# Expert slots put ahead of and behind each stage's own work, and state products moved behind value rows, in a fused decoder step

## The chip, the cores and the metric

The kernel runs on one core of a Trainium2 chip. The metric is the device time of the core in microseconds, from runs of the same program; a profile of one execution stands beside it.

## The reference

One step of a one-layer hybrid decoder, 1024 prompt tokens and 8 sampled tokens, model width 1024, all float32:

```
n  = rmsnorm(x);  qa, ka, va, qb, fb, ib, gb, ga, gbr = split(n @ w_in)
oa = rmsnorm(diff_attn(qa, ka, va)) * subln       # 4 heads, two softmax maps, causal;
                                                  # sampled tokens: 512 cached positions, 4 pages each
S  = exp(logf) * S + k^T v;  o = q S              # hgrn: 4 heads, 128x128 state, chunks of 64
ob = rmsnorm(o) * silu(gb)
h  = x + (sigmoid(ga) * (oa @ w_branch_a) + sigmoid(gbr) * (ob @ w_branch_b)) @ w_out
# PEER: 16384 experts; per token 8 heads choose 16 each = 128 experts
s1, s2 = top16 of the two half-key scores; idx, w = top16 of their sums, softmax
h += sum over the 128 chosen: w * gelu(n2 . expert_u[idx]) * expert_v[idx]
y  = rmsnorm(h)
```

## The kernel before, in words

The tokens are nine tiles of 128 (the last holds the 8 sampled tokens), in three groups: a (tiles 0, 1), b (2 to 4) and c (5 to 8, with the sampled one). For each group the program runs the stages `project`, `attend_prompt`, `hgrn`, (`attend_sample`, in c only), `hgrn_out`, `merge` and `route`. Then come `spread` and `dense`, which compute the experts of the tokens that aren't gathered, by multiplying with the whole expert tables. Every stage is a block with one instruction list for each engine and ends in `Stage.end()` (L160), a barrier of all engines. POOL's part of it waits until POOL's own transfers are done.

The experts of tiles 0 to 4 are gathered: 5 x 128 = 640 "expert slots". A slot is one expert for each of a tile's 128 tokens. `Side` issues it on three engines, in program order between the instructions of the stage that runs:

- `pool`: an indirect gather (L1565) of 128 rows of 8 KB (both halves of an expert) into one of 8 ring places, once the sum that used the place before is done. It runs up to 6 slots (ring 8 less LAG 2) ahead of the slots that are due.
- `dve`: the dot product (L1644) of slot b, then the sum (L1608) of slot b - 2.
- `act`: GELU of the dot (L1584) and the product with the slot's weight (L1586).

`side.dve(done, total)` issues all slots that are due at that point: `due` is `begun + share * done // total`, where `share` is the number of slots that `SHARES` gives the stage. A call with (1, 1) issues the rest. Group a has no side work (`Nothing`). `route` and `spread` have a share of 0 before. In most stages POOL has nothing of its own and does `side.pool(1, 1)`. In `attend_sample` POOL also gathers the cached key and value pages, 16 rows n in a ring of 6 (NRING), and calls `side.pool(n, 16)` between them.

The points the change touches:

- `attend_prompt`: ACT's exps and DVE's row maxima (L644, L647) go unit by unit with PE's scores; the last of DVE is L679, then PE turns the result (L579) and ACT copies it.
- `hgrn`: gates on ACT, then a chunk loop; `hgrn_out`: squares and norms on DVE, gate on ACT, PE transposes (L1281), ACT copies (L1252) that are saved (`obt_scratch`); the third copy waits for the first save.
- `attend_sample`: DVE multiplies cached keys (L1138); PE turns the scores (L1067), does the 32 state products (L1074), then the products with the maps (L1079, L1081), for which DVE prepares `pr` up to L1171, then the value rows (L1088), one for each of the 8 sequences, each when its rows have landed; DVE L1182 follows the last.
- `merge`: PE L1391 with weights `in_wb`, `in_wa`; DVE's first own work is L1452, its last L1473.
- `route`: DVE's first own work is L1826, its last L1930. `spread`: DVE's last is L2139. `dense`: PE L2206 and L2215.

## Time and profile before

| | us |
|---|---|
| median of 3 runs | 3865.19 |
| the runs | 3855.45, 3865.19, 4173.94 |
| the profiled execution | 3850.09 (span 3848.4) |

The lengths of the stages that have side work in the changed kernel, read as windows between the stages' barriers (us):

| stage | group b | group c |
|---|---|---|
| project | 203.3 | 225.3 |
| attend_prompt | 96.0 | 129.4 |
| hgrn | 77.5 | 77.5 |
| attend_sample | | 164.5 |
| hgrn_out | 28.7 | 39.6 |
| merge | 227.8 | 250.9 |
| route | 139.2 | 151.3 |
| spread | | 188.6 |
| dense | | 1353.8 |

The stages ahead of them, normalise and those of group a, take 487.7 us together. In the views PE is TensorE's matmuls, PEld its weight loads, DVE VectorE, ACT ScalarE, POOL GpSimd, SP SyncE; L1608 is line 1608 of the kernel. PEclk is the clock granted to TensorE as a share of 2.4 GHz, DMA the mean busy share of the 16 DMA engines. In a timeline a bracket behind a row tells how long the engine was idle before and what ended the wait.

### The profile page before, as it was taken

The numbers are of one execution on the slowest core, as the hardware profiler recorded it, in microseconds if no ns is written. First come the engines' busy times: TensorE is split into PE (matmuls) and PEld (weight loads), VectorE is DVE, ScalarE is ACT, GpSimd is POOL, SyncE is SP. The second block draws the span as 40 slices with busy tenths as digits, with TensorE's granted clock in tenths as the row PEclk, the third lists the DMA queues.
The fourth block names the chain that finished last, engine by engine and source line by source line (L and its number), as shares of the span: only waits on it lengthen the run. The fifth ranks groups of instructions, "written<-read, shape, count | busy, mean of one in ns | idle before, by whom it ended". The sixth has DMA issues, their size and how long they took to land. (4 is left out here: it accounts for less than half of the span.)

```text
span 3848.4 us, 30261 instructions
## 1 busy us (share of the span) xinstructions
PE 2857.7 (74%) x9486; PEld 1603.9 (42%) x9486; DVE 2471.6 (64%) x5235; ACT 927.3 (24%) x2189; POOL 1009.0 (26%) x746
## 2 busy tenths in 40 slices
PE   6749378525962794445399508699999999999998
PEld 5436344323531442322154306545555555555554
DVE  2231746774859666877267589766666666676666
ACT  1220111632311114611132115411112111121111
POOL 0000024122420342235233100033333333333332
PEclk9769689667986897766699758899999999999999
DMA  6234299556970896546689405499999999999996
GB/s 215 74 112 142 72 380 379 178 198 245 405 299 18 344 371 223 206 178 212 231 332 376 145 14 204 173 408 405 396 390 398 405 414 394 397 399 395 399 403 252
DMA packets 249838, 1075.90 MB, mean 280 GB/s; under 512 B 25336, under 2 KB 87800, under 8 KB 162240
## 3 DMA queue, kind: packets, MB, share of 16 engines
q0 software_dynamic: 99872, 704.82, 46.7%
q1 hardware_dynamic: 149808, 369.17, 25.5%
q8 instruction: 76, 1.25, 0.1%
q14 instruction: 82, 0.67, 0.1%
HBM read 1008.35 MB, written 65.55 MB: 279 GB/s over the span
## 5 line engine op out<-in xcount | busy, mean ns | idle before, releaser
L1565 POOL DMA_INDIRECT arena<-in_experts,arena x640 | 918.1, 1434 | 2020.6 <-DVE arena L1608 2001.8
L1608 DVE SCALAR_TENSOR_TENSOR arena<-arena 128x1024 f32<-128x1024 f32 x640 | 819.1, 1280 | 103.9 <-ACT arena L1586 103.7
L1644 DVE CUSTOM_DVE_ANT_0 arena<-arena 128x1024 f32<-128x1024 f32 x640 | 780.6, 1220 | 74.7 <-DMA arena<-in_experts,arena 61.7
L2206 PE MATMUL d_s_ps<-arena 128*128 128x384 f32 x2048 | 686.9, 487 | 22.2 <-DMA arena<-in_ut 22.2
L2215 PE MATMUL d_acc<-arena 128*128 128x512 f32 x1536 | 679.4, 592 | 0.0
L2206 PEld LDWEIGHTS d_s_ps<-arena 128*128 128x128 f32 x2048 | 386.9, 189 | 328.0 <-issue 80.1
L2215 PEld LDWEIGHTS d_acc<-arena 128*128 128x128 f32 x1536 | 291.2, 190 | 341.3 <-issue 307.2
L1584 ACT ACTIVATE arena<-arena 128x1 f32<-128x1 f32 x640 | 129.2, 202 | 971.0 <-DVE arena L1644 970.4
L2259 DVE TENSOR_TENSOR arena<-arena 128x384 f32<-128x384 f32 x128 | 71.7, 560 | 443.9 <-ACT arena L2237 431.6
L1586 ACT ACTIVATE arena<-arena 128x1 f32<-128x1 f32 x640 | 188.4, 294 | 20.7
L2237 ACT ACTIVATE arena<-d_s_ps 128x384 f32<-128x384 f32 x128 | 63.0, 492 | 441.1 <-PE d_s_ps L2206 441.1
L476 PE MATMUL ptc<-arena 128*128 128x392 f32 x256 | 88.6, 505 | 91.2 <-DMA arena<-in_w_t 86.2
L476 PE MATMUL ptb<-arena 128*128 128x384 f32 x256 | 90.3, 512 | 78.1 <-DMA arena<-in_w_t 67.0
L2033 PE MATMUL w_w_ps<-arena 128*128 128x128 f32 x768 | 112.0, 312 | 32.3 <-DVE arena L2110 30.0
L1540 POOL DMA_DIRECT2D arena<-records_scratch x5 | 3.0, 606 | 480.1 <-POOLq L161 480.1
L2033 PEld LDWEIGHTS w_w_ps<-arena 128*128 128x128 f32 x768 | 107.8, 217 | 41.1 <-DVE arena L2110 35.9
L2063 ACT COPY arena<-w_w_ps 128x512 f32<-128x512 f32 x96 | 96.3, 1060 | 92.3 <-PE w_w_ps L2033 92.3
L1391 PE MATMUL c_m_ps<-arena 128*128 128x392 f32 x256 | 90.2, 507 | 28.5 <-DMA arena<-in_wb 28.5
L1391 PE MATMUL b_m_ps<-arena 128*128 128x384 f32 x256 | 89.5, 505 | 29.0 <-DMA arena<-in_wb 29.0
L476 PEld LDWEIGHTS ptc<-arena 128*128 128x128 f32 x256 | 49.3, 194 | 130.2 <-issue 88.9
L2114 DVE TENSOR_SCALAR arena<-iota,arena 128x128 f32<-128x128 f32 x384 | 100.4, 342 | 0.0
L476 PEld LDWEIGHTS ptb<-arena 128*128 128x128 f32 x256 | 50.3, 199 | 117.6 <-issue 72.6
(446 smaller groups left out, 3290.3 us busy)
## 6 DMA issues: line engine op xcount, KB each, us to landing
arena<-in_ut SPq DMA_DIRECT2D x128, 512.0 KB, 13.0
arena<-in_vd SPq DMA_DIRECT2D x128, 512.0 KB, 10.2
arena<-in_w_t SPq DMA_DIRECT2D x96, 512.0 KB, 8.0
wd_scratch<-arena SPq DMA_DIRECT2D x12, 2048.0 KB, 7.0
arena<-wd_scratch SPq DMA_DIRECT2D x16, 1536.0 KB, 29.4
arena<-in_w_n SPq DMA_DIRECT2D x9, 2048.0 KB, 7.8
arena<-in_w_out SPq DMA_DIRECT2D x24, 512.0 KB, 8.4
arena<-in_w_query SPq DMA_DIRECT2D x24, 512.0 KB, 3.5
```

What stands on the lines that cost most here:

```text
L476: last = nc.tensor.matmul(pt[u][s][:, 0:n], wt[k % NW][:, d, :], xnt[:, d, a:a + n], start=(d == 0), stop=(d == KD - 1))
L1391: nc.tensor.matmul(g_ps[q % 2][x][:, 0:n], wg[u][x][:, d, :], xnt[:, d, t0:t0 + n], start=(d == 0), stop=(d == KD - 1))
L1565: pool.indirect_dma_start(out=c["ring"][:, s0 % RING, :], out_offset=None, in_=self.io["experts"], in_offset=bass.IndirectOffsetOnAxis(ap= ...
L1584: act.activation(c["dots"][:, r], c["dots"][:, r], ACT.Gelu).then_inc(self.gel_ready, 1)
L1586: act.activation(c["coef"][:, r], c["dots"][:, r], ACT.Copy, scale=self.entry(i)["w"][:, s0:s0 + 1]).then_inc(self.coef_ready, 1)
L1608: dve.scalar_tensor_tensor(out=h, in0=c["ring"][:, r, D:2 * D], scalar=c["coef"][:, r:r + 1], in1=h, op0=ALU.mult, op1=ALU.add).then_inc(s ...
L1644: dve.tensor_tensor_reduce(out=u, in0=u, in1=self.entry(i)["n2"], scale=1.0, scalar=0.0, op0=ALU.mult, op1=ALU.add, accum_out=c["dots"][:, ...
L2033: last = nc.tensor.matmul(w_ps[f % NW][:, k % 4, :], e1[n % 2][:, k, :], e2[n % 2][:, k, :], start=True, stop=True)
L2063: nc.scalar.copy(out[q % 2][:, :, k:k + 4].rearrange("p e t -> p t e"), w_ps[f % NW][:]).then_inc(four_taken, 1)
L2114: v.tensor_scalar(e2[n % 2][:, k, :], iota[:], slots[:, 2, at], slots[:, 0, at], ALU.is_equal, ALU.mult).then_inc(hot_ready, 1)
L2206: last = nc.tensor.matmul(s_ps[j % 2][:, 0:DN], us[j % NU][:, k, :], n2t[:, :, k, :], start=(k == 0), stop=(k == KD - 1))
L2215: last = nc.tensor.matmul(acc[x][:, n * 512:(n + 1) * 512], a[j % 3][:, x * P:(x + 1) * P], vs[j % NV][:, n * 512:(n + 1) * 512], start=(j ...
```

## The change

`side.act`, `side.dve` and `side.pool` are also called with `HEAD = (0, 1)` before a stage's first instruction and with `TAIL = (2, 1)` behind its last one. `SHARES` has two more numbers for each stage, the head and the tail. `due` gives the head at once, spreads `share - head - tail` over the stage's own calls, and gives the tail only to `TAIL`. In `merge` the last call (steps, steps) becomes `TAIL`; in `hgrn_out` the call (1, 2) goes and the head takes its place; in `attend_sample` the calls inside the loops go, the head stands behind the first step of each engine's list, the call (1, 1) on DVE stands ahead of its wait for the state products, and PE does these products (`states`) between value row 5 and 6 instead of before the map products. POOL's single call becomes `TAIL`, in `spread` with `HEAD` first.

Slots by stage, before to after, with head/inner/tail of after:

| stage | group b | group c |
|---|---|---|
| project | 46 to 40 (0/40/0) | 58 to 50 (0/50/0) |
| attend_prompt | 14 to 16 (3/10/3) | 20 to 22 (3/16/3) |
| hgrn | 12 to 14 (3/8/3) | 12 to 14 (3/8/3) |
| attend_sample | | 12 to 14 (3/8/3) |
| hgrn_out | 4 to 8 (4/0/4) | 6 to 9 (4/1/4) |
| merge | 54 to 44 (5/35/4) | 54 to 44 (5/35/4) |
| route | 0 to 7 (5/0/2) | 0 to 8 (6/0/2) |
| spread | | 0 to 6 (2/0/4) |
| dense | | 348 to 344 (6/338/0) |

The diff, cut to its core (the same calls of HEAD and TAIL stand in the other stages):

```diff
@@ -57,6 +57,8 @@
+HEAD, TAIL = (0, 1), (2, 1)
@@ -454,14 +456,15 @@
                 side.act(N_COLS + n + 1, total)
+            side.act(*TAIL)
         def _(dve):
-            side.dve(1, 1)
+            side.dve(*TAIL)
         def _(pool):
-            side.pool(1, 1)
+            side.pool(*TAIL)
@@ -620,6 +623,7 @@
+            side.act(*HEAD)
             exps(0)
@@ -688,10 +694,11 @@
             post(NG - 1)
+            side.dve(*TAIL)
         def _(pool):
-            side.pool(1, 1)
+            side.pool(*TAIL)
@@ -815,12 +823,14 @@
                 side.act(4 + i + 1, steps)
+            side.act(*TAIL)
+            side.dve(*HEAD)
             for b in range(2):
@@ -884,6 +894,7 @@
                 side.dve(4 + i + 1, steps)
+            side.dve(*TAIL)
             dve.wait_ge(state_ready, updates(NC))
@@ -1044,11 +1055,23 @@
-                side.pool(n, 2 * NS)
-            side.pool(1, 1)
+                if n == 0:
+                    side.pool(*HEAD)
+                elif n == NS + NRING - 1:
+                    side.pool(1, 1)
+            side.pool(*TAIL)
         def _(pe):
+            def states():
+                pe.wait_ge(qz_ready, NS)
+                pe.wait_ge(new_ready, NS)
+                for h in range(H):
+                    for b in range(NS):
+                        last = nc.tensor.matmul(so_ps[:, h, :], q_z[:, h, b, :], s0[:, b, h, :],
+                                                start=(b == 0), stop=(b == NS - 1))
+                last.then_inc(so_done, 1)
@@ -1067,13 +1090,6 @@
             last.then_inc(s_turned, 1)
-            pe.wait_ge(qz_ready, NS)
-            pe.wait_ge(new_ready, NS)
-            for h in range(H):
-                for b in range(NS):
-                    last = nc.tensor.matmul(so_ps[:, h, :], q_z[:, h, b, :], s0[:, b, h, :],
-                                            start=(b == 0), stop=(b == NS - 1))
-            last.then_inc(so_done, 1)
             pe.wait_ge(pr_ready, 1)
@@ -1089,6 +1105,8 @@
                 last.then_inc(v_used, 1)
+                if b == NRING - 1:
+                    states()
             pe.wait_ge(osel_ready, 1)
@@ -1108,7 +1126,8 @@
                 nc.scalar.copy(v_sb[:], v_ps[:]).then_inc(v_copied, 1)
-                side.act(b + 1, 2 * NS)
+                if b == 0:
+                    side.act(*HEAD)
             act.wait_ge(neg_ready, 1)
@@ -1118,6 +1137,7 @@
                                  ACT.Copy, scale=c["subln"][:, 0:1]).then_inc(oat_stored, 1)
+            side.act(*TAIL)
@@ -1130,6 +1150,7 @@
                 v.tensor_scalar(q_z[:, :, b, b], q_s[:, :, b], HG_SCALE, None, ALU.mult).then_inc(qz_ready, 1)
+            side.dve(*HEAD)
             for b in range(NS):
@@ -1157,7 +1178,6 @@
                 v.tensor_tensor(s0[:, b], s0[:, b], kv[:], ALU.add).then_inc(new_ready, 1)
-                side.dve(b + 1, 2 * NS)
             dve.wait_ge(ring_free, NS)
@@ -1175,9 +1195,9 @@
                 last.then_inc(wz_ready, 1) if b == NS - 1 else link(last)
+            side.dve(1, 1)
             dve.wait_ge(so_done, 1)
             link(v.tensor_copy(o_all[0:NS, len(g.tiles) - 1], so_ps[:]))
-            side.dve(1, 1)
             dve.wait_ge(v_used, NS)
@@ -1189,6 +1209,7 @@
             v.tensor_tensor(o_sb[:], o_sb[:], bcast(o_ss[:], [NS, H, DV], 2), ALU.mult).then_inc(on_ready, 1)
+            side.dve(*TAIL)
@@ -1235,13 +1256,13 @@
         def _(pool):
-            side.pool(1, 1)
+            side.pool(*TAIL)
         def _(act):
+            side.act(*HEAD)
             act.wait_ge(gate_landed, 16 * (1 + g.sampled))
             nc.scalar.activation(flat(gate), flat(gate), ACT.Silu).then_inc(silu_done, 1)
-            side.act(1, 2)
             act.wait_ge(ms_ready, 1)
@@ -1251,6 +1272,7 @@
                                      scale=c["gnorm"][:, 0:1]).then_inc(stored, 1)
+            side.act(*TAIL)
@@ -1258,7 +1280,7 @@
                 v.memset(gate[:, NG - 1], 0.0).then_inc(tail_clear, 1)
-            side.dve(1, 2)
+            side.dve(*HEAD)
             link(v.tensor_tensor(flat(squares), flat(o_all), flat(o_all), ALU.mult))
@@ -1270,6 +1292,7 @@
             side.dve(1, 1)
+            side.dve(*TAIL)
@@ -1438,12 +1462,13 @@
             turned(*tiles[NG - 1])
-            side.act(steps, steps)
+            side.act(*TAIL)
             v = nc.vector
+            side.dve(*HEAD)
             for k in range(KD):
@@ -1472,11 +1497,11 @@
                                        in1=norm2[0:R, :], op0=ALU.mult, op1=ALU.mult).then_inc(n2_ready, 1)
-            side.dve(steps, steps)
+            side.dve(*TAIL)
         def _(pool):
-            side.pool(1, 1)
+            side.pool(*TAIL)
@@ -1510,22 +1535,26 @@
         self.at = {"dve": 0, "act": 0, "pool": 0}
-        self.begun = self.given = self.share = self.open = 0
+        self.begun = self.given = self.share = self.open = self.head = self.tail = 0
         self.asked = self.stored = 0
-        share, self.open, self.last = SHARES[g.name, build]
+        share, self.open, self.last, self.head, self.tail = SHARES[g.name, build]
         self.begun = self.given
         self.share = self.given - self.begun
+        assert self.head + self.tail <= self.share or self.last
     def due(self, done, total):
-        if self.last and done == total:
+        if self.last and done >= total:
             return self.end
-        return self.begun + self.share * done // total
+        if done > total:
+            return self.given
+        return self.begun + self.head + (self.share - self.head - self.tail) * done // total
@@ -1567,7 +1596,7 @@
         self.at["pool"] = max(self.at["pool"], to)
-        if self.last and done == total and not self.closed["pool"]:
+        if self.last and done >= total and not self.closed["pool"]:
             self.closed["pool"] = True
@@ -1807,10 +1837,11 @@
                 side.act(HP + 4 * n + 4, steps)
+            side.act(*TAIL)
         def _(pool):
-            side.pool(1, 1)
+            side.pool(*TAIL)
@@ -2073,9 +2107,11 @@
             nc.scalar.activation(sm[:, 1:2], sm[:, 1:2], ACT.Sqrt).then_inc(rms_ready, 1)
+            side.act(*TAIL)
         def _(pool):
+            side.pool(*HEAD)
             pool.wait_ge(idx_ready, 1)
@@ -2084,7 +2120,7 @@
                 ).then_inc(ring_landed[b % NRING], 16)
-            side.pool(1, 1)
+            side.pool(*TAIL)
@@ -2345,12 +2385,16 @@
-SHARES = {("b_", project): (46, 2, False), ("b_", attend_prompt): (14, 2, False), ("b_", hgrn): (12, 2, False),
-          ("b_", hgrn_out): (4, 2, False), ("b_", merge): (54, 2, False), ("b_", route): (0, 2, False),
-          ("c_", project): (58, 5, False), ("c_", attend_prompt): (20, 5, False),
-          ("c_", attend_sample): (12, 5, False), ("c_", hgrn): (12, 5, False), ("c_", hgrn_out): (6, 5, False),
-          ("c_", merge): (54, 5, False), ("c_", route): (0, 5, False), ("c_", spread): (0, 5, False),
-          ("c_", dense): (640, 5, True)}
+SHARES = {("b_", project): (40, 2, False, 0, 0), ("b_", attend_prompt): (16, 2, False, 3, 3),
+          ("b_", hgrn): (14, 2, False, 3, 3), ("b_", hgrn_out): (8, 2, False, 4, 4),
+          ("b_", merge): (44, 2, False, 5, 4), ("b_", route): (7, 2, False, 5, 2),
+          ("c_", project): (50, 5, False, 0, 0), ("c_", attend_prompt): (22, 5, False, 3, 3),
+          ("c_", hgrn): (14, 5, False, 3, 3), ("c_", attend_sample): (14, 5, False, 3, 3),
+          ("c_", hgrn_out): (9, 5, False, 4, 4), ("c_", merge): (44, 5, False, 5, 4),
+          ("c_", route): (8, 5, False, 6, 2), ("c_", spread): (6, 5, False, 2, 4),
+          ("c_", dense): (640, 5, True, 6, 0)}
```

## Rows read from the trace of the kernel before

**Rows 1.** Page, part 4: the chain that ended last, share of the span by line.
```profile
PE d_s_ps L2206 17%; PE d_acc L2215 16%; DMA arena<-in_ut 1%; SPq L2190 0%; DVE arena L1608 0%; DVE arena L2271 0%; DVE arena L2266 0%; ACT arena L2241 0%; SPq L2176 0%; DVE arena L1644 0%; DVE arena L1617 0%; ACT arena L2244 0%; DVE arena L2270 0%; ACT arena L2237 0%; DVE arena L2268 0%
```

**Rows 2.** Windows by stage: us, busy us of each engine, PEclk, DMA share, GB/s.
```profile
487.70:691.00 203.30, 153.93 (x412) 78.93 (x412) 108.25 (x136) 34.55 (x121) 70.42 (x54) 0.89 0.96 383
691.40:787.40 96.00, 56.56 (x220) 35.18 (x220) 77.39 (x156) 65.81 (x119) 14.59 (x14) 0.66 0.48 162
787.80:865.30 77.50, 22.88 (x252) 19.83 (x252) 60.35 (x111) 28.85 (x51) 16.56 (x12) 0.63 0.56 200
865.80:894.50 28.70, 3.09 (x12) 2.29 (x12) 16.80 (x18) 10.55 (x17) 6.50 (x4) 0.50 0.59 201
894.90:1122.70 227.80, 178.00 (x504) 97.94 (x504) 147.88 (x198) 63.71 (x154) 80.35 (x54) 0.87 0.91 359
894.00:911.00 17.00, 0.35 (x1) 0.38 (x2) 0.00 (x0) 1.28 (x1) 0.00 (x0) 0.50 0.88 315
1123.20:1262.40 139.20, 52.62 (x224) 31.50 (x224) 115.34 (x698) 17.16 (x18) 0.00 (x0) 0.68 0.12 40
2493.50:3847.30 1353.80, 1325.81 (x3584) 678.09 (x3584) 905.16 (x1201) 248.25 (x842) 482.83 (x347) 0.99 0.98 390
```

**Rows 3.** Timeline, end of b's merge: start us, us, engine line op, out<-in.
```profile
1106.06 1.22 DVE L1644 CUSTOM_DVE_ANT_0 arena<-arena 128x1024 f32<-128x1024 f32 x1
1108.40 1.22 DVE L1644 CUSTOM_DVE_ANT_0 arena<-arena 128x1024 f32<-128x1024 f32 x1
1109.54 1.28 DVE L1608 SCALAR_TENSOR_TENSOR arena<-arena 128x1024 f32<-128x1024 f32 x1
1111.09 0.94 POOL L1565 DMA_INDIRECT arena<-in_experts,arena  x1 [0.67 <-DVE arena L1608]
1123.23 0.33 SPq L1726 DMA_DIRECT2D arena<-in_w_query  x1
```

**Rows 4.** Timeline, ends of b's route and of spread.
```profile
1262.98 1.23 DVE L1644 CUSTOM_DVE_ANT_0 arena<-arena 128x1024 f32<-128x1024 f32 x1 [3.06 <-PEq L161]
...
2488.40 1.27 DVE L2139 SCALAR_TENSOR_TENSOR arena<-arena 8x1024 f32<-8x1024 f32 x1
2493.56 2.65 SPq L2176 DMA_DIRECT2D arena<-n2t_scratch  x3
```

**Rows 5.** One line's view, L1565, the gathers.
```profile
DMA to landing us min/median/max: 5.5/10.6/30.8
```

**Rows 6.** Timeline, start and end of b's attend_prompt.
```profile
693.17 0.50 DVE L644 TENSOR_TENSOR b_sc<-b_sc,cmask 128x128 f32<-128x128 f32 x2 [15.99 <-PE b_sc L548]
...
780.73 0.69 DVE L679 TENSOR_TENSOR arena<-arena 128x512 f32<-128x512 f32 x1
```

**Rows 7.** Timeline, end of b's hgrn_out.
```profile
889.99 0.69 ACT L1252 ACTIVATE arena<-b_hp_t,gnorm 128x512 f32<-128x512 f32 x1 [5.28 <-DMA obt_scratch<-arena]
```

**Rows 8.** Timeline of attend_sample.
```profile
1706.64 2.29 DVE L1138 TENSOR_TENSOR arena<-arena 128x2048 f32<-128x2048 f32 x1 [7.36 <-DMA arena<-in_cache_k,cache_rows]
...
1795.84 9.14 PE L1074 MATMUL hs_o_ps<-arena 128*8 128x128 f32 x64
1798.62 0.23 DVE L1171 TENSOR_SCALAR arena<-own_token,arena 64x8 f32<-64x8 f32 x1
1804.92 1.07 PE L1079 MATMUL w_ps<-sum_maps,arena 64*128 64x32 f32 x8
```

**Rows 9.** Timeline, starts of b's merge and b's route.
```profile
910.65 8.01 PE L1391 MATMUL b_m_ps<-arena 128*128 128x384 f32 x16 [25.35 <-DMA arena<-in_wb]
...
929.93 0.56 DVE L1452 TENSOR_TENSOR arena<-arena,b_m_ps 128x384 f32<-128x384 f32 x1 [45.74 <-ACT arena L1423]
...
1140.30 1.28 DVE L1826 MAX8 arena<-b_r_s_ps 128x8 f32<-128x128 f32 x6 [29.48 <-PE b_r_s_ps L1765]
```

**Rows 10.** DMA issues, the weight loads in project of a, then of b.
```profile
arena<-in_w_t SPq DMA_DIRECT2D x16, 512.0 KB, 4.8
...
arena<-in_w_t SPq DMA_DIRECT2D x16, 512.0 KB, 19.0
```

More of the change, by code:

```diff
@@ L1237, in _ @@
         def _(pool):
-            side.pool(1, 1)
+            side.pool(*TAIL)
         @block.scalar
         def _(act):
+            side.act(*HEAD)
             act.wait_ge(gate_landed, 16 * (1 + g.sampled))
             nc.scalar.activation(flat(gate), flat(gate), ACT.Silu).then_inc(silu_done, 1)
-            side.act(1, 2)
             act.wait_ge(ms_ready, 1)
@@ L1416, in _ @@
         def _(act):
+            side.act(*HEAD)
             for q in range(NSL * KD):
@@ L1446, in _ @@
             v = nc.vector
+            side.dve(*HEAD)
             for k in range(KD):
@@ L1786, in _ @@
         def _(act):
+            side.act(*HEAD)
             for h in range(HP):
@@ L1837, in _ @@
                 v.memset(q_own, 0.0).then_inc(own_clear, 1)
+            side.dve(*HEAD)
             lists = [((n, x), P) for n, t, cols in tiles for x in range(2)]
@@ L1932, in _ @@
                 side.dve(HP + 4 * n + 4, steps)
+            side.dve(*TAIL)
 def spread(nc, top, io, c, g, side, low):
@@ L2057, in _ @@
         def _(act):
+            side.act(*HEAD)
             for f in range(fours):
@@ L2075, in _ @@
             nc.scalar.activation(sm[:, 1:2], sm[:, 1:2], ACT.Sqrt).then_inc(rms_ready, 1)
+            side.act(*TAIL)
         @block.gpsimd
         def _(pool):
+            side.pool(*HEAD)
             pool.wait_ge(idx_ready, 1)
@@ L2086, in _ @@
                 ).then_inc(ring_landed[b % NRING], 16)
-            side.pool(1, 1)
+            side.pool(*TAIL)
         @block.vector
@@ L2094, in _ @@
             link.mark(v.memset(coef_s, 0.0))
+            side.dve(*HEAD)
             for d in range(ND):
@@ L2140, in _ @@
                                    op0=ALU.mult, op1=ALU.mult).then_inc(y_ready, 1)
+            side.dve(*TAIL)
 def dense(nc, top, io, c, g, side, low):
@@ L2232, in _ @@
         def _(act):
+            side.act(*HEAD)
             for j in range(BLOCKS):
@@ L2247, in _ @@
         def _(pool):
-            side.pool(1, 1)
+            side.pool(*TAIL)
         @block.vector
@@ L2253, in _ @@
             v = nc.vector
+            side.dve(*HEAD)
             for j in range(BLOCKS):
```

## The prediction, blind

> **What bounds the kernel now.** I read four things in turn: the chain that ended last, the busy time by stage, the timeline at the stage ends, and the DMA issues. The chain [rows 1] ends in `dense`: its two matmul lines are 33% of the span. The windows by stage [rows 2] show the same from the side: in `dense` (1353.8 us) PE is busy 1325.8, at a granted clock of 0.99, the 2.4 GHz level, while the DMA engines are 98% busy and DVE is busy for only 905. So `dense` is bound by PE, with the DMA engines just behind; the expert slots in it are under cover. The stages before it are another matter. In `route` of group b PE is busy 53 of 139 us, DVE 115, and the DMA engines 12%. In `merge` of b it is PE, 178 of 228, at DMA 91%. Attention (96.0) and hgrn (77.5) have no full engine: they are chains through PE, ACT and DVE.
>
> Then the ends. A slot, back to back, is a dot (L1644) and a sum (L1608): from 1106.06 to 1108.40 [rows 3], 2.34 us. In `merge` of b the last sum ends at 1110.82, its release lets POOL issue one more gather at 1111.09, and the next stage's first instruction is at 1123.23: 12.4 us after the sum. In `route` and `spread`, without a gather, it is otherwise [rows 4]: DVE starts again 3.06 us after `route`'s last instruction, which ended at 1259.92, and `spread` ends on DVE at 2489.67 with the next stage's first load at 2493.56, 3.9 us. So a stage with slots ends when its last gather has landed, since POOL comes to the barrier only then. A gather takes 5.5 us at least, 10.6 in the median, to land [rows 5]. For a stage end with little other traffic I take 8.5 from issue to landing, and 9.9 from the last sum to the stage's end.
>
> **The change part by part.** The change moves slots from inside of a stage to its head and tail, and gives `route` and `spread` slots for the first time. `dense` gets 344 instead of 348, nothing by the above.
>
> *Tails.* A tail delays nothing inside a stage, but lies bare behind it: DVE does n slots of 2.34 us after its last own work, then the last gather lands.
> Attention, 3 slots behind the last own DVE instruction where none was: it ends at 781.42 and the stage at 787.4 [rows 2, 6]; 781.42 + 7.0 + 9.9 = 798.3, about 10.5 more; twice 21.
> `route`, 2 slots: 1259.9 + 4.7 + 9.9 = 1274.5 against 1262.4, taken as 11.6 for b and 10 for c: 21.6.
> `spread`, 4 slots: 2489.67 + 9.4 + 9.9 = 2509.0 against 2493.6, taken as 15.4.
> hgrn had 2 slots behind its last own instruction and gets 5: 3 x 2.34 = 7, twice 14. `merge` goes from 5 to 8: 7 and, where the load was slower already, 6: 13. Together 85. Were the landing hidden (0 for a stage that had no gather at its end) the five new ends would save 6.9 x 5 = 35 of it; with the 12.4 of [rows 3] they would cost 12 more.
>
> *hgrn_out.* It has 28.7 us [rows 2] and gets 8 slots for 4 in b, 9 for 6 in c: 4 x 2.34 = 9.4 and 3 x 2.34 = 7.0. ACT's last copy waits 5.28 us for a save and ends at 890.68 [rows 7]; the tail's coefficients come only behind it, and with them the sums. I take 11 for b, 6 for c: 17 (12 to 24).
>
> *attend_sample.* The 32 state products (9.14 us from 1795.84) stand between the scores and the map products, which begin at 1804.92, though DVE's last step towards them ends at 1798.85 [rows 8]: 6.1 us late. Moved behind value row 5 they fall where PE waits for cache rows, and the value chain comes earlier by 6.1 to 9.1; with the inner slots out of the loops I take 9.5. The tail, 3 slots where none was and a landing, takes 12.5 back. Sum +3 (from -6 to +12). Its head of 3 slots costs nothing: DVE waits 7.36 us for cache rows before its first [rows 8].
>
> *Heads.* `route`: DVE's first own work is at 1140.30, 17 us into the stage [rows 9]; five slots are 11.7 us: nothing. Without that cover they would cost 11.7 and 14. `spread` and c's `dense` have similar covers: I take 0 and 3 (0 to 8 for `dense`, since PE's first matmul waits for a load there too). Attention: DVE's first own work is at 693.17, 1.8 us in [rows 6]; a head of three ends 7.0 in, so 5 in b and 4 in c: 9 (0 to 14). hgrn: ACT's gates wait for the head's coefficients, 3.4 each: 7. `merge`: DVE is free until 929.93, but PE's first matmul waits for weights until 910.65 [rows 9], and in those 17 us the DMA engines are busy 88% at 315 GB/s [rows 2]. A gather is 128 rows of 8 KB, 1.05 MB; five freed by the head are 5.2 MB, 17 us at that rate; part of them fits behind the loads. I take 9 for each merge, 18 in all (0 to 30). Heads: 0 + 3 + 9 + 7 + 18 = 37. That gathers do hold up other loads is in [rows 10]: a weight load of 512 KB lands in 4.8 us in `project` of a, without gathers, and in 19.0 in b. (The Trainium skill, "DMA: Bandwidth & Descriptors", section "Issuing engines are not separate DMA queues", says that DMAs started by any engine end on the same 16 DMA engines and interleave; the trace's 4.8 against 19.0 agrees. By it heads at merges cost as above; if queues were apart they would cost nothing and the sum would be 18 less.)
>
> *Slots gone from inside.* `project` of b loses 6, of c 8. At DMA 96% and 383 GB/s [rows 2] a gather is 2.7 us of the transfers that bound it, so 16 and 22 at most; much of it only lets weights come sooner than PE takes them; I take 11 and 8. Attention loses 4 and 4 of its inner slots, on a chain where one costs 0 to 2.3: 5 and 3.5. hgrn: 7 each, 14. `merge` has 10 fewer slots, some 14 fewer inside, under PE at 178 of 228: 6.5 and 3, since only PE's short waits for DVE go. Together -51 (0 to -110).
>
> Sum: 85 + 17 + 3 + 37 - 51 = +91. The profiled execution took 3850.09 us (span 3848.4), so 3941. The median of the runs shown, 3865.19, is 15 above that execution, the lowest 5 above it; I put the median of after at 3941 + 5 = 3946.
>
> **The rivals.**
> (A, the other side) The landing of the last gather is a fixed cost of the stage end, under which the tail slots run free, and each slot taken from inside gives its 2.34 back. Tails and the hgrn_out lump drop from 102 to 20, heads stay, and some 50 inner slots at 2.34 give -117: 3850 + 20 + 3 + 37 - 117 = 3793, about 3780 if merges start unhindered too. It decides from where the tail's sums end before the gather that was issued already lands. For it: 12.4 us of nothing on DVE behind a sum [rows 3]. Against: each sum frees a ring place and so issues a gather of its own, and the landing counts from the last one.
> (B, within 2%) The chain stages give their inner slots back in full and merges don't feel the head: -18 for the heads, -11 more from inside: 91 - 29 = +62, 3912 to 3917. For it: the loads are issued at the stage's first instruction, the gathers only as the head's sums free places, and may queue behind. Against: 19.0 against 4.8 us [rows 10].
> (C, dearer) All new ends meet laden queues at 12.4 us and the merges start 15 late, `dense` 8: 91 + 12 + 12 + 5, and some 10 in spread and hgrn_out: +130, 3980 to 3986.
> (D) Slots only change places: what a stage loses another gains, and the covers are equal: 3856 to 3865. For it: of 640 slots 4 leave `dense`, all others stay ahead of it. Against: [rows 4], ends that had no landing get one.
>
> **How the numbers follow.** Chances: my forecast 0.48 (its own range 3920 to 3975), B 0.22, C 0.17, D 0.08, A 0.05. The range of 8 in 10 leaves out A and D and the far part of C: 3885 to 3995. Two per cent is 77 us and about what a measurement of this kernel can tell from no change: the bound is at 3942.5, in the middle of my forecast. Of its 0.48, 0.31 lie above; with C that is 0.48 slower. Same: 0.17 + 0.22 + 0.08 = 0.47. Faster: A, 0.05.
>
> **What would show it.** In us, by stage, before to after: attention 96 to 106 and 129 to 140; hgrn 77.5 to 81, twice; hgrn_out 28.7 to 40, in c 40 to 46; `merge` 228 to 237 and 251 to 263; `route` 139 to 151 and 151 to 161; attend_sample 164.5 to 168; `spread` 189 to 204; `project` 203 to 192 and 225 to 217; `dense` 1354 to 1357. At the ends of `route` and `spread` a gather would be the last thing before the barrier, some 10 us behind the last sum. In attend_sample the map products would follow the softmax at once. I would be wrong if `route` and `spread` end 3 us behind DVE as before (A), if merges' first matmul stays at 15.7 us after the stage's start (B), or if `dense` grows by more than 8 (C).

## The result, and the profile after

The changed kernel takes 3967.07 us (median of 4 runs, 3957.59 to 3971.93) against 3860.32 for the kernel before. The ratio is 1.0281, with a 95% interval from 1.0247 to 1.0315: slower by 2.8%. The ratio leaves out one slow run of the kernel before (4173.94), so it is not quite the quotient of the two medians. The execution profiled for it took 3971.93 us (span 3970.2), the longest of the four, so its stages add up to 122 us more than before, where the medians differ by 107.

The stages, read as windows from one barrier's end to the next (us). "Foreseen" is the prediction's own list.

| stage | b: before | foreseen | after | c: before | foreseen | after |
|---|---|---|---|---|---|---|
| project | 203.8 | 192 | 199.8 | 225.7 | 217 | 215.6 |
| attend_prompt | 96.4 | 106 | 110.4 | 129.8 | 140 | 140.4 |
| hgrn | 78.0 | 81 | 80.6 | 78.0 | 81 | 81.0 |
| attend_sample | | | | 165.0 | 168 | 170.2 |
| hgrn_out | 29.2 | 40 | 37.0 | 40.0 | 46 | 42.0 |
| merge | 228.2 | 237 | 238.3 | 251.4 | 263 | 268.3 |
| route | 139.7 | 151 | 150.8 | 151.8 | 161 | 163.1 |
| spread | | | | 189.1 | 204 | 208.4 |
| dense | | | | 1354.8 | 1357 | 1373.3 |

(These lengths include the barrier of some 0.5 us, which the windows of [rows 2] leave out.) The windows of the changed kernel that answer to [rows 2], in the same order and with the same columns (length, busy us of PE, PEld, DVE, ACT and POOL, PEclk, DMA share, GB/s), and `spread` last but one:

```profile
487.60:687.00 199.40, 154.01 (x412) 79.57 (x412) 94.19 (x119) 32.08 (x109) 62.98 (x48) 0.89 0.92 361
690.60:800.60 110.00, 61.15 (x220) 39.02 (x220) 82.47 (x162) 62.95 (x120) 17.94 (x16) 0.58 0.46 160
801.10:881.20 80.10, 20.35 (x252) 18.16 (x252) 65.20 (x117) 30.18 (x55) 18.77 (x14) 0.65 0.59 220
881.70:918.20 36.50, 3.01 (x12) 2.28 (x12) 26.26 (x30) 11.38 (x24) 13.21 (x8) 0.55 0.74 273
918.70:1156.50 237.80, 174.87 (x504) 96.90 (x504) 124.01 (x168) 58.74 (x134) 66.45 (x44) 0.85 0.79 300
918.00:935.00 17.00, 0.00 (x0) 0.00 (x0) 11.79 (x15) 3.77 (x11) 7.64 (x5) 0.50 0.89 331
1157.00:1307.30 150.30, 52.70 (x224) 31.46 (x224) 131.89 (x719) 21.92 (x33) 9.74 (x7) 0.67 0.24 86
2388.50:2596.00 207.50, 139.94 (x843) 112.97 (x843) 180.00 (x461) 103.54 (x121) 23.04 (x15) 0.87 0.51 199
2596.80:3969.10 1372.30, 1329.33 (x3584) 679.35 (x3584) 895.86 (x1189) 244.95 (x833) 476.27 (x343) 0.98 0.96 381
```

What to see: the engines do the same work in a longer time. PE is busy 52.7 us in `route` of b as before, but DVE has 132 instead of 115: the seven slots. In `dense` PE is busy 1329 us as before (1326), and the other 15 us of the stage's growth are time in which PE has nothing to do. In the 17 us around the start of `merge` (918 to 935) PE now has no matmul at all, while DVE and POOL are busy with the head.

The ends of attention and of `route` of group b. Columns as in [rows 3]; L684 and L1962 are DVE's last own instructions, L1637 is the sum of a slot (its dot is L1673), L1594 the gather, and the last SP row is the first instruction of the next stage:

```profile
784.95 0.69 DVE L684 TENSOR_TENSOR arena<-arena 128x512 f32<-128x512 f32 x1
791.38 1.28 DVE L1637 SCALAR_TENSOR_TENSOR arena<-arena 128x1024 f32<-128x1024 f32 x1
792.93 0.94 POOL L1594 DMA_INDIRECT arena<-in_experts,arena  x1 [0.66 <-DVE arena L1637]
801.16 0.90 SPq L774 DMA_DIRECT2D arena<-hqf_scratch  x2
...
1294.53 0.29 DVE L1962 TENSOR_TENSOR arena<-arena 128x128 f32<-128x128 f32 x1
1298.22 1.28 DVE L1637 SCALAR_TENSOR_TENSOR arena<-arena 128x1024 f32<-128x1024 f32 x1
1299.78 0.94 POOL L1594 DMA_INDIRECT arena<-in_experts,arena  x1 [0.67 <-DVE arena L1637]
1307.86 0.53 SPq L394 DMA_DIRECT2D arena<-xnt_scratch  x1
```

In attention the last own instruction ends at 785.64, three slots follow to 792.66, the gather that the last sum set free is issued at 792.93, and the next stage begins at 801.16: 8.5 us after the sum, 15.5 after the stage's own work on DVE. In `route` it is 4.7 us of sums and 8.4 of landing, where [rows 4] had 3.06 in all. In group c the same stretches behind the last sum are 9.2 and 8.2 us.

The starts of `merge` and of `dense`, and attend_sample, against [rows 9] and [rows 8]:

```profile
921.53 1.68 POOL L1594 DMA_INDIRECT arena<-in_experts,arena  x1 [10.41 <-DVE arena L1637]
930.89 0.94 POOL L1594 DMA_INDIRECT arena<-in_experts,arena  x1 [0.66 <-DVE arena L1637]
...
946.78 3.47 PE L1414 MATMUL b_m_ps<-arena 128*128 128x384 f32 x5 [44.64 <-DMA arena<-in_wb]
...
1845.76 1.91 PE L1095 MATMUL w_ps<-sum_maps,arena 64*128 64x32 f32 x8 [2.98 <-DVE arena L1191]
1851.67 22.23 PE L1104 MATMUL as_o_ps<-arena 128*32 128x512 f32 x48
1873.73 7.15 PE L1071 MATMUL hs_o_ps<-arena 128*8 128x128 f32 x64
1880.72 7.03 PE L1104 MATMUL as_o_ps<-arena 128*32 128x512 f32 x16
1887.86 0.68 DVE L1202 TENSOR_TENSOR arena<-as_o_ps,own_head 32x512 f32<-32x512 f32 x1 [6.26 <-PE as_o_ps L1104]
...
2604.58 7.56 PE L2244 MATMUL d_s_ps<-arena 128*128 128x384 f32 x16 [37.91 <-DMA arena<-in_ut]
2627.74 13.11 PE L2244 MATMUL d_s_ps<-arena 128*128 128x384 f32 x32 [15.60 <-DMA arena<-in_ut]
```

`merge` starts at 918.7; POOL issues five gathers between 921.5 and 930.9, and PE's first matmul is at 946.78, 28.1 us in instead of 15.7 (the idle time in the bracket counts back into the stage before). In `dense` the first 16 matmuls are on time, then PE waits 15.60 us for the next block of weights.

### The profile page after: what moved, and what is told of

The parts are those of the page before. It is cut to its first block and busy times, and to the rows that moved or that the text cites. A ratio compares the mean times of both kernels' runs of the same rounds, so it can differ in the third digit from the quotient of the medians.

```text
span 3970.2 us, 30258 instructions
## 1 busy us (share of the span) xinstructions
PE 2853.2 (72%) x9486; PEld 1603.3 (40%) x9486; DVE 2471.8 (62%) x5235; ACT 925.6 (23%) x2186; POOL 1023.1 (26%) x746
## 3 DMA queue, kind: packets, MB, share of 16 engines
q0 software_dynamic: 99872, 704.82, 45.8%
## 5 line engine op out<-in xcount | busy, mean ns | idle before, releaser
L1594 POOL DMA_INDIRECT arena<-in_experts,arena x640 | 929.0, 1452 | 2280.5 <-DVE arena L1637 2257.6
L1637 DVE SCALAR_TENSOR_TENSOR arena<-arena 128x1024 f32<-128x1024 f32 x640 | 819.3, 1280 | 133.4 <-ACT arena L1615 133.2
L1673 DVE CUSTOM_DVE_ANT_0 arena<-arena 128x1024 f32<-128x1024 f32 x640 | 780.6, 1220 | 164.6 <-PEq L163 110.5
L479 PE MATMUL ptc<-arena 128*128 128x392 f32 x256 | 88.7, 509 | 98.8 <-DMA arena<-in_w_t 96.3
```

Of the source, the lines that this page charges most:

```text
L479: last = nc.tensor.matmul(pt[u][s][:, 0:n], wt[k % NW][:, d, :], xnt[:, d, a:a + n], start=(d == 0), stop=(d == KD - 1))
L1594: pool.indirect_dma_start(out=c["ring"][:, s0 % RING, :], out_offset=None, in_=self.io["experts"], in_offset=bass.IndirectOffsetOnAxis(ap= ...
L1637: dve.scalar_tensor_tensor(out=h, in0=c["ring"][:, r, D:2 * D], scalar=c["coef"][:, r:r + 1], in1=h, op0=ALU.mult, op1=ALU.add).then_inc(s ...
L1673: dve.tensor_tensor_reduce(out=u, in0=u, in1=self.entry(i)["n2"], scale=1.0, scalar=0.0, op0=ALU.mult, op1=ALU.add, accum_out=c["dots"][:, ...
```

## The experiments

The totals beside the kernel before on the same chip. Each experiment has one run, except the eleventh (5 runs, interval given below); the kernel before has one beside e1 to e10 and nine beside e11 and e12. Stages that an edit leaves alone differ by up to 3 us between these runs, so a single difference below that is not firm.

| run | kernel, us | kernel before, us |
|---|---|---|
| e1_no_tails | 3878.29 | 3858.29 |
| e2_no_heads | 3940.44 | 3858.29 |
| e3_states_only | 3846.81 | 3858.29 |
| e4_old_shares | 3854.34 | 3858.29 |
| e5_no_load_heads | 3921.09 | 3855.21 |
| e6_after_short_ahead | 3890.47 | 3855.21 |
| e7_before_short_ahead | 3807.70 | 3855.21 |
| e8_shares_and_ahead | 3779.96 | 3855.21 |
| e9_dense_more | 3784.93 | 3849.82 |
| e10_sample_more | 3785.83 | 3849.82 |
| e11_best | 3766.58 | 3856.28 |
| e12_gathers_held | 3948.51 | 3856.28 |

**The tails taken out.**

```diff
-("b_", attend_prompt): (16, 2, False, 3, 3), ("b_", route): (7, 2, False, 5, 2), ("c_", spread): (6, 5, False, 2, 4),
+("b_", attend_prompt): (16, 2, False, 3, 0), ("b_", route): (5, 2, False, 5, 0), ("c_", spread): (2, 5, False, 2, 0),
+# and so in every stage; a tail's slots go inside, in route and spread to dense
```

> The changed kernel with every tail set to 0: the tail slots of attention, hgrn, attend_sample, hgrn_out and merge go back between the stage's own instructions, those of route (2 and 2) and spread (4) go to dense. Theory (a tail is bare, 2.34 us a slot, and a landing of the last gather behind it): route of b from 150.8 to about 140, of c from 163.1 to 152, spread from 208.4 to about 192, attention of b from 110.4 to 103 and of c from 140.4 to 135, merge of b from 238.3 to 234, attend_sample from 170.2 to 160; in all 70 to 80 us less than 3967, about 3893. Rival (a stage's length goes by how many slots it holds, wherever they stand): attention, hgrn and merge keep their lengths within 1 us, only route and spread fall, in all about 40 less.

Measured: 3878.29, 89 us less than the changed kernel's median; by stage, `route` 141.1 and 153.6 (9.7 and 9.5 less), `spread` 187.0 (21.4 less), attention 98.8 and 136.9 (11.6 and 3.5 less), `merge` 228.1 and 250.7 (10.2 and 17.6 less), attend_sample 161.8 (8.4 less), hgrn 79.0 and 80.0, `dense` 1371.4. hgrn_out got longer, 38.2 and 45.8 (1 and 4 us). The end of attention of b now:

```profile
776.75 0.94 POOL L1594 DMA_INDIRECT arena<-in_experts,arena  x1 [0.67 <-DVE arena L1637]
779.22 0.69 DVE L684 TENSOR_TENSOR arena<-arena 128x512 f32<-128x512 f32 x1
785.75 0.90 SPq L774 DMA_DIRECT2D arena<-hqf_scratch  x2
```

The last gather is issued before DVE's last own instruction and lands beside the save of the result, so the stage ends 5.8 us after DVE. The rival, a stage's length by its number of slots, falls: attention of b holds 16 slots in both kernels and is 11.6 us shorter. The tails are 94 of the 122 us between the profiles. This is what they cost net of the same slots standing inside, and more than the 70 to 80 of the text above. By stage it is uneven: attention of c gives 3.5 us and of b 11.6, the merges 10.2 and 17.6.

**The heads taken out, all of them, then only those at loads.**

```diff
-("b_", merge): (44, 2, False, 5, 4), ("c_", merge): (44, 5, False, 5, 4), ("c_", dense): (640, 5, True, 6, 0)
+("b_", merge): (44, 2, False, 0, 4), ("c_", merge): (44, 5, False, 0, 4), ("c_", dense): (640, 5, True, 0, 0)
+# e5: these three alone; e2: every head, those of route and spread to dense
```

> The changed kernel with every head set to 0: the head slots of attention, hgrn, attend_sample, hgrn_out and merge go between the stage's own instructions, those of route (5 and 6) and spread (2) go to dense. Theory (a head is free on DVE where DVE waits anyway, but its gathers hold up the stage's loads): merge of b from 238.3 to 230 and of c from 268.3 to 258, PE's first matmul there back from 28 to 16 us after the start; dense from 1373.3 to 1357; attention of b 110.4 to 107; route unchanged within 1 us; in all 35 to 45 less, about 3927. Rival (heads cost only where DVE is late, the loads don't feel them): merges and dense keep their lengths within 2 us, and only attention and hgrn fall, in all 10 less.

> The changed kernel with the heads of the two merges and of dense alone set to 0 (their slots go between the stage's own instructions, all other heads and tails stay). Theory (the head's gathers hold up the weights that PE waits for): PE's first matmul in merge comes back from 28 to 16 us after the start; merge of b 238.3 to about 227, of c 268.3 to 256, dense 1373.3 to 1360; in all 35 less than 3967, about 3932. Rival (the slots cost their own time on DVE wherever they stand): the three stages keep their lengths within 3 us.

Measured: e2 3940.44, only 27 less than 3967; e5 3921.09, 46 less. In e5 `merge` is 224.4 and 253.4 (13.9 and 14.9 less) and `dense` 1357.8 (15.5 less); the other stages stay within 3 us. So these three heads cost 44 us more than the same slots spread over their stages. PE's first matmul of b's `merge` is back at 15.7 us after the start of the stage at 911.5:

```profile
927.27 3.54 PE L1414 MATMUL b_m_ps<-arena 128*128 128x384 f32 x5 [32.52 <-DMA arena<-in_wb]
```

e2 fell short of its expectation because a head is not always the worse place: hgrn_out went from 37.0 to 42.2 and from 42.0 to 57.4, hgrn from 81 to 83, attention of c from 140.4 to 143.6, attend_sample from 170.2 to 176.2 (attention of b fell, from 110.4 to 104.2). In hgrn_out the head's slots run while the gate is being loaded; without it all of them stand in one lump in front of the saves: in b ACT's last copy ends 28.3 us into the stage, with the head 22.7. `route` moved by 0.6 us in b for 5 slots less: there the head is nearly free, as forecast. In c it moved by 3.8 for 6.

**The gathers of these heads held back, their slots left in place.**

```diff
         def _(pool):           # merge
+            pool.wait_ge(slice_done, 1)
             side.pool(*TAIL)
         def _(pool):           # dense
+            pool.wait_ge(s_done, 1)
             side.pool(*TAIL)
```

> The changed kernel with two waits more on POOL: in merge its gathers start only when PE's first slice is done, in dense when PE's first block is done. The head's slots still run on DVE and ACT at the stage's start, on what has landed before; only their gathers are held. Theory (it is the gathers' traffic, not the slots, that makes merge and dense start late): PE's first matmul in merge back from 28 to 16 us after the start, merge of b 238.3 to 227, of c 268.3 to 257, dense 1373.3 to 1360; in all about 3931. Rival (the slots' own work at the stage's start holds it up): the first matmul stays at 28 us, and the held gathers make it longer still.

Measured: 3948.51; `merge` 230.9 and 256.7 (7.4 and 11.6 less), `dense` 1369.3 (4 less). The slots still run on DVE at the start of the stage, yet PE starts at 15.6 and 15.8 us into the stage. PE's first matmul in b's `merge`, POOL's first gather there, and PE's long wait in `dense`:

```profile
931.87 8.11 PE L1414 MATMUL b_m_ps<-arena 128*128 128x384 f32 x16 [32.40 <-DMA arena<-in_wb]
...
950.58 0.94 POOL L1595 DMA_INDIRECT arena<-in_experts,arena  x1 [42.14 <-PE b_m_ps L1417]
...
2689.12 3.56 PE L2245 MATMUL d_s_ps<-arena 128*128 128x384 f32 x5 [16.74 <-DMA arena<-in_ut]
```

So in `merge` it is the gathers' traffic and not the slots' work that made PE late. Held back, it still costs a part: the merges keep 6.5 and 3.3 us of the 13.9 and 14.9 that e5 took away. In `dense` the theory holds only by half, and the total is 17 us above the 3931 expected. PE starts on time and runs without the 15.6 us gap, but a gap of 16.74 us for the same kind of load comes 95 us into the stage, where the kernel before waits 4.99 us and e5 7.45. In this stage the DMA engines have no free time (96 to 98% over the stage), and the burst of six gathers, 6.3 MB, that is held back is for the larger part paid later: `dense` stays 11.5 us above e5, where the same slots are spread over the stage.

**The state products alone.**

```diff
-            (32 products, L1074)        # before the wait for pr_ready
             pe.wait_ge(pr_ready, 1)
             ...
                 last.then_inc(v_used, 1)
+                if b == NRING - 1:
+                    states()
```

> The kernel before with one part of the change alone: the 32 state products behind value row 5, and DVE's call (1, 1) ahead of its wait for them. Theory: the value chain comes 6 to 9 us earlier, attend_sample from 165.0 to about 157, all other stages unchanged, in all about 8 less than before (3852). Rival (the value rows of the cache are late, so PE only waits longer for them): attend_sample stays at 165 within 1 us.

Measured: 3846.81; attend_sample 162.1 (2.9 less; e4, e7 and e8, which also have this order, take 161.0 to 162.5), other stages within 2 us. PE's rows, L1081 the map products, L1090 the value rows, L1057 the state products:

```profile
1801.77 1.91 PE L1081 MATMUL w_ps<-sum_maps,arena 64*128 64x32 f32 x8 [2.98 <-DVE arena L1175]
1826.48 3.62 PE L1090 MATMUL as_o_ps<-arena 128*32 128x512 f32 x8 [2.88 <-DMA arena<-in_cache_v,cache_rows]
1832.90 4.95 PE L1090 MATMUL as_o_ps<-arena 128*32 128x512 f32 x8 [2.80 <-DMA arena<-in_cache_v,cache_rows]
1837.68 7.15 PE L1057 MATMUL hs_o_ps<-arena 128*8 128x128 f32 x64
1844.67 7.03 PE L1090 MATMUL as_o_ps<-arena 128*32 128x512 f32 x16
```

Neither 8 nor 0. The map products now start as soon as DVE's last step is done (it ends at 1801.72), where they were 6.1 us late. But the state products do not fall into a wait: PE still waits for the cache rows of values 4 and 5 (2.88 and 2.80 us), then does the state products for 7.15 us while the rows of the last two sequences are there already, since these follow in one piece of 16 matmuls. So the products are on the path here as they were in their old place.

**The new calls with the old shares.**

```diff
-SHARES = {("b_", project): (40, 2, False, 0, 0), ("b_", attend_prompt): (16, 2, False, 3, 3), ...
+SHARES = {("b_", project): (46, 2, False, 0, 0), ("b_", attend_prompt): (14, 2, False, 0, 0), ...
```

> The changed kernel with the shares of the kernel before and no head and no tail: what is left of the change is the order in attend_sample and the places of its calls and of those in hgrn_out. Theory (heads, tails and shares carry the whole loss): every stage within 1 us of before except attend_sample, some 8 less, and hgrn_out within 3; in all 3850 to 3860. Rival (the moved calls themselves cost something, because the 12 slots of attend_sample now stand in one lump): attend_sample at 165 or more.

Measured: 3854.34, attend_sample 161.2 (3.8 less), hgrn_out 33.3 and 43.4 (4.1 and 3.4 more, since its slots now stand in one place), the rest within 3 us. The calls cost nothing in sum; heads, tails and shares are the whole loss.

**The look-ahead cut short at the end of every stage.**

```diff
-        to = min(self.open * SLOTS, self.due(done, total) + RING - self.LAG)
+        to = min(self.open * SLOTS, self.due(done, total) + RING - self.LAG,
+                 self.end if self.last else self.given + RING - self.LAG - 4)
```

> The changed kernel with one number changed: at a stage's end POOL stops its look-ahead 4 slots short (2 instead of 6 slots beyond the stage's share), so the gathers that the tail's last sums set free are issued at the start of the next stage. Heads, tails and shares stay. Theory (behind the tail's last sum lies the landing of the last gather): from the last sum to the stage's end 3 to 4 us instead of 8 to 10 in attention, route and spread, so route of b 150.8 to 144 and spread 208.4 to 202, and every stage with a head behind it starts later, since its third slot has not been gathered: attention and hgrn give it back, some 5 to 10 us each. Rival (the end waits for the sum's own chain and the barrier, not for a landing): from the last sum to the end it stays 8 us.

Measured: 3890.47, 77 us less than the changed kernel. `route` 143.2 and 154.8, `spread` 194.7, attention 103.9 and 133.5, both projects 185.0 and 211.8; `dense` got longer, 1382.3. The end of b's attention in this kernel (here the sum is L1638):

```profile
777.42 1.28 DVE L1638 SCALAR_TENSOR_TENSOR arena<-arena 128x1024 f32<-128x1024 f32 x1
779.49 0.90 SPq L774 DMA_DIRECT2D arena<-hqf_scratch  x2
```

The last sum ends at 778.70 and the next stage begins 0.8 us later, where it was 8.5: what lay behind the tail's sums is the landing of the last gathers. What is left of the tail is its three slots, 7.0 us. The text above expected attention and hgrn to give the gain back at their heads; they did not, each got 4 to 7 us shorter. The gathers that were left over went to the next stage's start, and there the loads show it: PE's first matmul in b's `merge` comes at 38.3 us instead of 28.1, and `dense`, which now has 10 gathers at its start, is 27.4 us above the kernel before, where 6 had made it 18.5.

**The same at chosen ends of the kernel before, then with other shares.**

```diff
# both also have the state products where e3 has them
+SHORT = {("b_", project): 3, ("b_", merge): 5, ("c_", project): 3, ("c_", merge): 5}
-        to = min(self.open * SLOTS, self.due(done, total) + RING - self.LAG)
+        to = min(self.open * SLOTS, self.due(done, total) + RING - self.LAG,
+                 self.end if self.last else self.given + RING - self.LAG - self.short)
+# e8: also ("b_", hgrn): 5, and attention 20 and 26, project 44 and 56, merge 50, hgrn_out 0, dense 358
```

> The kernel before with the state products moved (as in the run of that part alone), and POOL's look-ahead cut by 3 slots at the ends of the two projects and by 5 at the ends of the two merges: the last gathers are issued in the next stage, where no slot is due for the first 8 us or at all. Theory: merge of b from 227.7 to about 220, of c from 250.9 to 240, project of b 203.6 to 199 and of c 225.4 to 218, attention and route the same within 2 us; in all 25 to 30 less than 3847, about 3820. Rival (the next stage's loads are held up by what was left to it): attention and route grow by what merge and project lose.

> The same as the run with the shorter look-ahead, and other shares: hgrn_out has no slots (before 4 and 6), attention 20 and 26 instead of 14 and 20, project 44 and 56 instead of 46 and 58, merge 50 and 50 instead of 54 and 54, dense takes 10 more. Theory (a slot inside of attention costs about 1 us, a lump in hgrn_out 2.3 and a landing): hgrn_out 29 to 20 and 40 to 32, attention +5 each, merge 5 less each, project 2 less each, dense +6; about 3800. Rival (what leaves one stage costs the same in the next): within 5 us of the run with the shorter look-ahead alone.

Measured: 3807.70 and 3779.96; e7 is 39 us below e3, where 25 to 30 were expected. In e7 project is 195.3 and 214.7 (8 and 11 less than in e3), `merge` 217.5 and 232.2 (10 and 19 less); of the stages behind them only `route` of c grew, by 4.2. In e8 hgrn_out is 24.2 and 23.5 without a slot (29.2 and 40.0 before), and b's hgrn 69.0 instead of 78.0. Attention with 6 slots more is 109.0 and 137.2: 2.1 and 1.0 us a slot, the dearer of the two twice what was expected.

**How much dense takes.**

```diff
+# e9:  project 48, 60; attention 14, 20; merge 48, 48; attend_sample 12; dense 366 slots
+# e10: project 46, 58; attention 14, 20; merge 50, 50; attend_sample 18; dense 360 slots
+# both: SHORT 5 also at hgrn and project of c, 4 at project of b
```

> As the run with other shares and the shorter look-ahead, with attention back at 14 and 20 slots, project 48 and 60, merge 48 and 48, hgrn_out none, dense 18 more than before; look-ahead short by 5 at the end of hgrn of c and project of c too, by 4 at project of b. Theory (a slot costs 2.1 us inside attention, 1.7 inside merge, about 0.4 inside project, and dense takes some more behind PE): attention 109 to 96 and 137 to 130, merge 210.6 to 207 and 225.2 to 221, hgrn of c 78.4 to 69, project 194.5 to 196 and 216.8 to 218, dense 1358.5 to 1364; in all 3753 against 3780. Rival (dense is bound by its transfers too, so each slot more costs the 2.7 us of its gather): dense 1380, in all 3769.

> The same look-ahead, with project 46 and 58, merge 50 and 50, attend_sample 18 instead of 12 and dense 14 more than before. Theory (attend_sample's early half waits for cache rows, so six slots more cost less than 2.34 us each there, but its DVE is busy 103 of 165 us): attend_sample 161 to 167; dense 1361; in all about 3760. Rival (the slots there hold up the cache rows' own gathers on the same engine): attend_sample 175 or more.

(The "14 more" in the second text should be 12, also where e11's text repeats it.) Measured: 3784.93 and 3785.83. `dense` took 1386.7 and 1384.1, so for e9 the rival came true and more, and for e10 the 1361 of the text was missed by 23. Two windows of e8 (358 slots in `dense`) and of e9, columns as before:

```profile
3000.00:3400.00 400.00, 400.00 (x1087) 204.59 (x1086) 277.65 (x369) 75.66 (x258) 151.65 (x110) 1.00 1.01 409
3000.00:3400.00 400.00, 391.65 (x1055) 199.46 (x1054) 275.23 (x365) 74.67 (x255) 151.22 (x108) 0.99 1.01 405
```

In e8 PE works through the 400 us, in e9 it misses 8, with the DMA engines at 1.01 in both. attend_sample with 18 slots took 177.7, as e10's rival had it, beside 167.9 with 12 in e9: 1.6 us a slot, and the 5 gathers left to it from hgrn of c take back 4 to 6 of the 9 us that hgrn gained (attend_sample 165.9 in e11 and 167.9 in e9, against 162.1 in e3).

**A version that is faster than both.**

```diff
+# project 52, 62; attention 14, 20; hgrn 12, 12; attend_sample 12; hgrn_out 0, 0; merge 51, 51; dense 354
+# SHORT as in e9
```

> The same look-ahead as in the two runs before and dense held at 6 slots more than in the kernel before, since 10 more cost 4 us there and 14 more cost 30: project 52 and 62, attention 14 and 20, hgrn 12 and 12, attend_sample 12, hgrn_out none, merge 51 and 51. Theory (dense has a spare of about 10 slots and then pays for each gather; a slot in project costs 0.7 to 0.9): dense 1356, project 196 and 212, merge 211 and 227, attend_sample 168, all together about 3757, 2.5% faster than before. Rival (the late time in dense comes from something other than its share): dense 1380, in all 3781.

Measured: 3766.58 (3761.92 to 3774.61), ratio to the kernel before 0.9775, interval 0.976 to 0.979. `dense` is back at 1358.2, `merge` 208.7 and 226.1, hgrn_out 24.1 and 23.5, hgrn 70.9 and 69.8. Project of b took 201.1, 5 more than expected, and the total is 10 above the 3757 of the text. How much each of its changes gives was not tried one by one.

## Why the prediction was right, and where it was off

*The direction and the cause.* Right: tails bare behind the stage, each with a landing, and heads in the way of loads. e1 takes 94 of 122 us away by the tails alone, e6 shows that the landing is the part behind the sums, e12 shows in `merge` that the heads act through their gathers. That the change would be slower by more than 2% was still close to a toss by the text's own chances (0.48 against 0.47 for no change), and rival D, slots that only change places, falls with the 107 us.

*The landing.* The prediction took 9.9 us from the last sum to the end, at light load; the rows of after have 8.5 and 8.4 (9.2 and 8.2 in group c), not the 12.4 of rival C. Rival A, a fixed cost under which the tail runs free, is refuted by the same rows: a gather is issued behind each sum, and the stage ends 8.5 us behind the last one.

*spread's tail.* Foreseen 15.4, measured 19.3 for the stage and 21.4 between e1 and after. The mis-sized term is the landing, 15.9 us from the last sum to the stage's end instead of 9.9: the last gather is issued at 2584.63, 3.6 us after the last sum's end at 2581.02, because one before it held POOL for 7.57 us from 2574.27, and the next stage starts 12.3 us after its issue. These 6 us more are 4 in the stage, whose own work ended 2 us earlier than before.

*merge's head.* Foreseen 9 each; PE's first matmul came 12.4 us later in b (28.1 against 15.7), and e5 puts the whole head at 13.9 and 14.9. Rival B, that the loads don't feel it, falls. The prediction assumed that part of the 5.2 MB would fit behind the loads; nearly none did. Five gathers at the 315 GB/s of [rows 2] are 17 us, and 12.4 is what became of them. Here rival C's size, 15 for each, was the right one.

*dense.* The one step that failed outright, also by the prediction's own sign ("if `dense` grows by more than 8"): a head at its start priced at 3 us with a bound of 8, on the ground that PE waits for its first load there anyway. The first load was not late; the later ones were. It measured 18.5 (15.5 between after and e5), twice what rival C had. [rows 2] said what was needed: with the DMA engines at 98% nothing catches up, and six gathers of 1.05 MB at 390 GB/s are 16 us. In this stage, without spare transfer time, the head cost the time of its bytes.

*attend_sample.* Foreseen: 9.5 us gained, 12.5 given back, +3. Measured: DVE's last own instruction ends 12.6 us earlier in the stage (148.2 against 160.8 us), the tail gives 17.8 back where 12.5 was foreseen, +5.2. The gain is not from where it was forecast: e3 gives the reordered products 2.9. The rest comes from the slots taken out of the loops: the value rows now run 48 matmuls without a wait (22.23 us from 1851.67), since no expert gather stands between theirs on POOL. e4 has that too, without a head, but there the rows of the last two sequences are gathered behind 12 expert gathers and PE waits 9.86 us for them; in e1 and e2 they stand behind 11, and it waits 5.7; in the changed kernel, with 3 slots in the head and 3 in the tail, behind 8, and it does not wait.

*hgrn_out.* Foreseen 11 and 6, measured 7.8 and 2.0: the head works while the gate is loaded, which the sum left out. That it covered 7 us of the misses above is luck.

*Slots from inside.* Project of b gave back 3.9 for 6 slots, not 11, of c 10.1 for 8 (foreseen 8). hgrn came out as forecast (2.6 and 3.0 for 3.4). `route` too (11.1 and 11.4 for 11.6 and 10).

In sum the stages added 122 us in the profiled execution where 91 was foreseen; `dense` is 15.5 of the 31, the merges 6, `spread` 4, attention 4, project of b 7, the stages of group a 3, and hgrn_out takes 7 back. The two medians stand 107 apart, so 3967 lies inside the range, 21 above the number. It is nearer to rival C, which put 3980 to 3986: C had the better sizes for the merges and for `spread`, and the worse ones for the landings in attention and `route`.

## What to carry to other kernels

Work that is meant to fill gaps must be priced at the barrier. Behind a stage's last own instruction each piece costs its full time (2.34 us a slot here), and the last transfer that it sets free costs its landing as well (some 8 us here). A look-ahead that stops a few transfers short of the barrier takes that landing away (10 to 19 us at each merge here). Ahead of a stage it can be nearly free on the engine that waits (0.6 us for five slots in `route` of b), and still costs the transfers it starts wherever the stage's own loads are what the first matmul waits for. Where the DMA engines are busy all the time, as in `dense`, most of a burst is paid, now or later.

## What the runs showed of the hardware that was not expected

- The head's gathers slow the issuing of other loads, not only their transfers. In `merge` of b the weights that PE waits for (`in_wb`) are issued 6.5 us into the stage, after two gathers. The two loads of these weights in the changed kernel, and of e12 where the gathers are held (start, length, L1377 is the issue):

```profile
925.22 2.67 SPq L1377 DMA_DIRECT2D arena<-in_wb  x1
936.07 3.01 SPq L1377 DMA_DIRECT2D arena<-in_wb  x1
```

```profile
921.82 0.43 SPq L1377 DMA_DIRECT2D arena<-in_wb  x1
923.81 0.45 SPq L1377 DMA_DIRECT2D arena<-in_wb  x1
```

  One issue on SP takes 2.7 to 3.0 us beside the gathers and 0.4 without, so the second set of weights is issued 17.3 us into the stage instead of 7.6. For PE's first matmul, 12.4 us late, the issue is the smaller part: the first set's last issue ends 9.1 us into the stage instead of 6.0. The rest is in the landings: `obt_scratch`, also loaded at the start, takes 22.6 us from issue to landing instead of 10.2. (The Trainium skill, "DMA: Bandwidth & Descriptors", section "Issuing engines are not separate DMA queues", says that transfers interleave whoever starts them, which e12 bears out with 15.6 against 28.1 us. It calls the time to initiate a DMA usually small relative to the DMA itself. Here it is 2.7 us beside a median of 14.5 from issue to landing of `in_wb`. That full queues make the issue slow would be a guess; no run here tests it.)
- Holding the burst back in `dense` moved PE's extra wait by some 80 us and shrank it only in part: 15.60 us at 15 us into the stage in the changed kernel, and 16.74 at 95 in e12, where e5 waits 7.45 us anyway.
- `dense` takes 10 slots more for 4 us (358 slots, 1358.5), but 12 and 18 more for 29 and 32 us (360 slots 1384.1, 366 slots 1386.7). The slots' own transfers would explain 2.7 us each, not a step of 26 us for two. The traces show what the step is made of: over `dense` PE waits for `in_ut` twice in e8, 24.9 us in all, six times in e10, 41.7 us, and nine times in e9, 45.6 us; and its busy time is 1326.8, 1335.6 and 1334.3 us. The second part is the clock: behind a wait of 4.94 us in e9, in which PE was idle, the granted clock is 0.50 for the first 2.4 us, the 1.2 GHz level, and 1.00 again 4.9 us after the wait; the 16 matmuls there take 7.51 us, where 16 of the same line take 5.34 in the kernel before. Why the loads come late so often with 360 slots and not with 358 is open. The kernels have one run each, on different chips; the kernel before took 3849.82 us on the chip of e9 and e10 and 3855.21 on that of e8, which does not point to a slower chip.
